# Sixteen experts in another order, with the listed experts' results added in the last step

**Profiler page.** One profiled execution on the slowest core, in us unless ns is written; L12 is line 12 of the kernel. 1 busy time (PEld: TensorE's weight loads), 2 busy tenths in 40 slices (PEclk: granted clock), 3 DMA queues, 4 the chain that ended last, 5 costly groups with the idle time before them and its releaser, 6 DMA issues.

```text
span 1628.6 us, 23144 instructions
## 1 busy us (share of the span) xinstructions
PE 1462.8 (90%) x9442; PEld 1184.8 (73%) x9442; DVE 918.2 (56%) x1263; ACT 671.4 (41%) x870; POOL 252.6 (16%) x311
## 2 busy tenths in 40 slices
PE   3999989797678889999869989999999899999997
PEld 2679876475568867656537877689998776899986
DVE  3668556746556867444124975664445656554555
ACT  5324314452223452344113445554443755534344
POOL 0013371230214103111102930000000000000000
PEclk8999999897678988999999999999999999999999
DMA  9778710010331833999997544335545443354541
GB/s 349 277 252 294 175 39 1 7 24 7 91 80 55 318 104 139 350 377 344 396 396 272 180 163 155 132 113 204 181 181 206 156 156 122 125 184 179 206 176 58
DMA packets 152731, 294.15 MB, mean 181 GB/s; under 512 B 33671, under 2 KB 36878, under 8 KB 152625
## 3 DMA queue, kind: packets, MB, share of 16 engines
q1 hardware_dynamic: 136016, 270.50, 46.7%
q0 software_dynamic: 6672, 18.63, 3.6%
q10 hardware_dynamic: 9936, 3.54, 0.8%
HBM read 283.15 MB, written 9.49 MB: 180 GB/s over the span
## 4 chain that ended last, share of the span: by engine, by line
PE 67%; DVE 11%; ACT 6%; issue 5%; DMA 5%; DVEq 2%; ACTq 1%; POOL 1%; PEld 1%; POOLq 0%; SPq 0%; PEldq 0%
PE psum L220 17%; PE psum L222 16%; PE psum L221 16%; DMA raw<-in_moe_w_dram 3%; PE psum L2727 2%; DVE macc L298 1%; DVE w_low L190 1%; ACT w_high L185 1%; DVE w_low L2546 1%; DVE w_low L208 1%; PE psum L2661 1%; PE psum L817 1%; ACT w_high L2536 1%; DVEq L297 1%; PE psum L1606 1%
## 5 line engine op out<-in xcount | busy, mean ns | idle before, releaser
L190 DVE TENSOR_TENSOR w_low<-raw,w_high 128x4096 fp32r<-128x4096 f32 (+1 forms) x56 | 247.6, 4422 | 211.1 <-ACT w_high L185 209.5
L185 ACT ACTIVATE w_high<-raw 128x4096 fp32r<-128x4096 f32 (+1 forms) x59 | 213.1, 3611 | 146.0 <-DMA raw<-in_w_up_dram 84.4
L222 PE MATMUL psum<-actA_high,w_low 128*128 128x256 f32 x512 | 144.9, 283 | 0.0
L221 PE MATMUL psum<-actA_low,w_high 128*128 128x256 f32 x512 | 144.9, 283 | 0.0
L220 PE MATMUL psum<-actA_high,w_high 128*128 128x256 f32 x512 | 144.8, 283 | 0.0
L220 PE MATMUL psum<-w_high,act_high 128*128 128x512 f32 x304 | 122.6, 403 | 18.7 <-DVE act_low L457 7.9
L2546 DVE TENSOR_TENSOR w_low<-raw,w_high 128x2048 fp32r<-128x2048 f32 x42 | 96.2, 2316 | 68.0 <-ACT w_high L2536 67.8
L221 PE MATMUL psum<-w_low,act_high 128*128 128x512 f32 x304 | 120.2, 395 | 0.0
L222 PE MATMUL psum<-w_high,act_low 128*128 128x512 f32 x304 | 120.2, 395 | 0.0
L220 PE MATMUL psum<-w_high,ff_high 128*128 128x512 f32 x256 | 100.0, 390 | 0.0
L221 PE MATMUL psum<-w_low,ff_high 128*128 128x512 f32 x256 | 99.8, 390 | 0.0
(11 more groups left out here) (589 smaller groups left out, 3268.6 us busy)
## 6 DMA issues: line engine op xcount, KB each, us to landing
raw<-in_moe_w_dram SPq DMA_DIRECT2D x90, 1024.0 KB, 7.9
raw<-in_w_in_dram SPq DMA_DIRECT2D x20, 2048.0 KB, 8.7
raw<-in_w_up_dram SPq DMA_DIRECT2D x16, 2048.0 KB, 7.9
raw<-in_w_down_dram SPq DMA_DIRECT2D x16, 2048.0 KB, 7.8
modw<-in_mod_w_dram SPq DMA_DIRECT2D x12, 2048.0 KB, 12.0
raw<-in_w_out_dram SPq DMA_DIRECT2D x5, 2048.0 KB, 7.8
raw<-in_w_gate_dram SPq DMA_DIRECT2D x4, 2048.0 KB, 7.7
raw<-in_moe_w_dram SPq DMA_DIRECT2D x3, 2048.0 KB, 9.1
```

Source lines behind the costliest of these rows:

```text
L185: act.activation(WH[n % NSLOT][:, 0:elems], RAW[n % NSLOT][:, 0:elems], ACT.Copy).then_inc(s_wh, 1)
L190: dve.tensor_tensor(WL[n % NSLOT][:, 0:elems], RAW[n % NSLOT][:, 0:elems], WH[n % NSLOT][:, 0:elems].bitcast(F32), ALU.subtract).then_inc( ...
L221: pe.matmul(o, aH, wL, start=False, stop=False)
L222: return pe.matmul(o, aL, wH, start=False, stop=stop)
```

**Starting point.**

| what | value |
|---|---|
| median of 3 runs | 1627.23 us (1626.73 to 1629.83) |
| profiled execution, its own time | 1630.36 us |
| profiled execution, span | 1628.6 us |
| PE busy | 1462.8 us (90%) |
| DVE busy | 918.2 us (56%) |
| ACT busy | 671.4 us (41%) |
| DMA, mean over the span | 181 GB/s |
| chain that ended last | PE 67%, DVE 11%, ACT 6%, issue 5%, DMA 5% |

**Task.**

```python
def moe(h, router_w, router_bias, w1, w3, w2):
    ...
    gate = jnp.sum(jax.nn.one_hot(top_idx, N_EXPERTS, dtype=f) * wts[..., None], axis=1).astype(t.dtype)
    out = jnp.zeros_like(t)
    for e in range(N_EXPERTS):          # 16 experts, top 2 of each token
        hid = jax.nn.silu(t @ w1[e]) * (t @ w3[e])
        out = out + gate[:, e:e + 1] * (hid @ w2[e])
    return out.reshape(shp)
...
x = x + m_x[5] * moe(h2_x, router_w, router_bias, moe_w1[l], moe_w3[l], moe_w2[l])
```

**Modification.** The order of the ranks changes: full experts now stand at steps 0, 5, 10 and 15, large lists at 1, 3, 7 and 12, small lists elsewhere. The groups of lists that are gathered together follow the order. A full expert in the middle is added to `accm` like step 0, without the factor `mg5`; since its banks are also those of the gathers, TensorE waits for the gathers' copies (`copied`). The collected rows, the factor and the residual are done per token tile in the last step, and the constants of the second block (masks, angles, sines) are made at later steps.

```diff
-    PLACES = (15, 3, 9, 4, 11, 5, 14, 6, 10, 12, 13, 7, 8, 2, 1, 0)
+    PLACES = (15, 3, 9, 4, 11, 2, 14, 5, 10, 12, 1, 13, 6, 7, 8, 0)
...
-    GROUPS = ((1,), (2, 4, 6), (3,), (5,), (7,), (8, 9, 10), (11, 12))
-    GATHERED_AT = {1: 2, 3: 3, 5: 4, 6: 5, 8: 6}
+    GROUPS = ((1,), (2, 4, 6), (3,), (7,), (8, 9, 11), (12,), (13, 14))
+    GATHERED_AT = {1: 2, 3: 3, 6: 4, 7: 5, 9: 6}
...
+    def copied(pe, i):
+
+        g = max([1] + [g for at, g in GATHERED_AT.items() if at < i])
+        pe.wait_ge(X["gaA"], since("gaA", banks_before(g + 1) // 2))
+        pe.wait_ge(X["gaV"], since("gaV", banks_before(g + 1) // 2))
...
-            if i == E - 6:
+            if i == E - 3:
                 const2_iota(pool)
...
+        elif i > 0:
+            copied(pe, i - 1)
         inner_tensor(pe, i, n_w1(i), 0, after=after)
...
             pe.wait_ge(X["acc"], since("acc", i))
+            if not listed(i):
+                copied(pe, i)
...
-            if i == E - 4:
-                const2_scalar(act)
+        rows_scalar(act, E - 2)
         both_high(act, n_w2(E - 1))
         split_high(act, NB)
         for t in range(NT):
             act.wait_ge(X["hT"], since("hT", turned(E - 1) + t + 1))
             act.activation(hidH[:, :, P * t:P * (t + 1)], bank3(2 + t), ACT.Copy).then_inc(M["hH2"], 1)
+        const2_scalar(act)
         split_high(act, NB + 1)
...
-    def scaled_vector(dve, i):
...
-    def into_residual(dve):
...
-    def collect_vector(dve):
-
-        dve.wait_ge(X["coll"], since("coll", 16 * TOPK * NT))
+    def collect_vector(dve, t):
+
         for c in range(TOPK):
-            for t in range(NT):
-                m = NT * c + t
...
+            m = NT * c + t
+            dve.scalar_tensor_tensor(out=accm[:, t, :], in0=coll[:, m, :], scalar=gsel[:, m:m + 1],
+                                     in1=accm[:, t, :], op0=ALU.mult, op1=ALU.add)
             dve.drain()
+
+    def residual_vector(dve, t):
+
+        dve.tensor_tensor(accm[:, t, :], accm[:, t, :], mg5[:, :], ALU.mult)
+        dve.drain()
+        dve.tensor_tensor(xres[:, t, :], xres[:, t, :], accm[:, t, :], ALU.add)
+        dve.drain()
...
             if i > 1 and not listed(i - 1):
-                scaled_vector(dve, i - 1)
+                dense_vector(dve, i - 1)
...
-            if i == E - 2:
-                into_residual(dve)
...
-            if i == E - 3:
-                collect_vector(dve)
-                dve.wait_ge(M["v2_in"], 32)
-                for t in range(NT):
-                    dve.tensor_tensor(accm[:, t, :], accm[:, t, :], mg5[:, :], ALU.mult)
-                dve.drain()
-                into_residual(dve)
...
-        both_low(dve, n_w2(E - 1))
-        scaled_vector(dve, E - 2)
-        into_residual(dve)
+        low_half(dve, n_w2(E - 1), 0)
         dve.wait_ge(M["silu"], E)
         dve.wait_ge(X["u"], since("u", 1))
         last_product(dve, 0)
+        low_half(dve, n_w2(E - 1), 1)
         dve.wait_ge(M["hH2"], larger_before(E))
         last_hidden(dve, 0)
         dve.wait_ge(s_wdone, n_w3(E - 1) + 1)
         last_product(dve, 1)
         low_part(dve, NB, 0, 4)
-        low_part(dve, NB, 1, 4)
+        dve.wait_ge(X["coll"], since("coll", 16 * TOPK * NT))
+        dve.wait_ge(M["v2_in"], 32)
+        collect_vector(dve, 0)
         dve.wait_ge(M["hH2"], larger_before(E) + 1)
         last_hidden(dve, 1)
-        low_part(dve, NB, 2, 4)
-        low_part(dve, NB, 3, 4)
+        residual_vector(dve, 0)
         dve.wait_ge(B["gcol"], 1)
         last_vector(dve, 0, 0)
         last_vector(dve, 0, 1)
+        for i in range(1, 4):
+            low_part(dve, NB, i, 4)
         turn_vector(dve, 0, 0, 0, 0)
         turn_vector(dve, 0, 0, 0, 1)
+        collect_vector(dve, 1)
+        residual_vector(dve, 1)
         last_vector(dve, 1, 0)
         last_vector(dve, 1, 1)
...
-    CONST2 = {E - 6: (counts_vector, masks_vector), E - 5: (angles_vector,)}
+    CONST2 = {E - 3: (counts_vector, masks_vector), E - 2: (angles_vector,)}
```

More of the change, by code:

```diff
@@ L2952, in gate_of @@
         return gate[:, t, 0:1] if i == 0 else gater[:, t, place(i):place(i) + 1]
-    def scaled_vector(dve, i):
-        dve.wait_ge(s_wdone, n_w2(i) + 1)
-        for t in range(NT):
[L2958 to L2961, removed]
-    def into_residual(dve):
-        dve.tensor_tensor(xres[:, :, :], xres[:, :, :], accm[:, :, :], ALU.add)
-        dve.drain()
     def dense_vector(dve, i):
@@ L2977, in dense_vector @@
         dve.drain().then_inc(X["acc"], 1)
-    def collect_vector(dve):
-        dve.wait_ge(X["coll"], since("coll", 16 * TOPK * NT))
+    def collect_vector(dve, t):
         for c in range(TOPK):
-            for t in range(NT):
-                m = NT * c + t
-                dve.scalar_tensor_tensor(out=accm[:, t, :], in0=coll[:, m, :], scalar=gsel[:, m:m + 1],
-                                         in1=accm[:, t, :], op0=ALU.mult, op1=ALU.add)
+            m = NT * c + t
+            dve.scalar_tensor_tensor(out=accm[:, t, :], in0=coll[:, m, :], scalar=gsel[:, m:m + 1],
+                                     in1=accm[:, t, :], op0=ALU.mult, op1=ALU.add)
             dve.drain()
+    def residual_vector(dve, t):
[3 more added lines that the diff above has]
+        dve.drain()
     def moe_vector(dve):
```

**Effect.** The edit cost 1.2% of the run time.

The kernel became slower: 1650.93 us (median of 4 runs, 1639.89 to 1655.14) against 1628.53 us (4 runs). The ratio to before is 1.0119, 95% interval 1.0089 to 1.0148. The profiled execution took 1654.76 us with a span of 1653.0 us, 24.4 us more than the span before.

A forecast was written before the change was run, and what follows sets the result against it. The prediction took transfers to bound the expert stage among short lists and TensorE in full experts. Overlapping them gains 25 us, the longer tail costs 8, so 17 us less: 1610 us, range 1596 to 1622.

The forecast's parts named there:

- The gain of 25 us from mixing full experts with short lists: Expert stage: full experts 5 and 10 run while short lists' weights stream; expert 14 ends at 902 us instead of 927.
- the rate of the loads among short lists: Weight loads in the expert stage: 6.3 MB an expert at 394 GB/s, 15.9 us; expert 15's panel split possible at 879 us.
- added only 9 us: Expert 15's first panel: allowance for loads stopping under full experts with three panel slots, moving its split from 879 to 888 us.
- The end of expert 14 before: Old kernel, late expert stage: taken as 11.3 us (48 matmuls) ahead of 938.7, so 927 us.
- The load of 7.67 us behind them: End of the expert stage: load of the next layer's panel after expert 15's third panel, said to stay.
- The tail's 8 us: End of the expert stage: collected rows' additions, scaling and residual, an estimated 11 us of VectorE, partly in waits; 8 us charged.
- The price of a small list, 6 us: TensorE work of one short list in the expert stage, estimated at 6 us against 34 us for a full expert.
- The way to the other side: Slots fill under each full expert, loads stand still 13 us twice, expert 14 ends near 927: 1635 us; chance of slower 0.08.

**Why the prediction was wrong.**

It forecast 1610 us, 17 us faster; the kernel became slower, 1650.93 against 1628.53 us (ratio 1.0119). The main cause is the new last step: the last short list now runs right before the last full expert, so its rows are stored, collected and added in the chain that ends the stage. From the product of step 15's first tile to the last panel split that TensorE waits for (the tail), the kernel before took 23.3 us and the changed one 40.5 us, 17.2 of the 24.4 us that the profiled executions differ by. The expected gain, which should have outweighed this, did not appear.

- **The gain of 25 us from mixing full experts with short lists: missed.** The forecast took the rate of the loads among short lists, 15.9 us an expert (16.0 by 6.3 MB at 394 GB/s), as going on under the full experts, and added only 9 us "because three panel slots let the loads stop now and then under a full expert". That is the step that failed. Step 15's first panel was split at 916.6 us, not at 888: 37 us over the transfer rate, not 9. Some 4 us of that arose before the product of step 1. While the full experts of steps 5 and 10 ran, the DMA share was 0.73 over 45 us and 0.74 over 51 us, so the loads stood still for some 12 and 13 us (estimates from these shares). From the product of step 1 to that of step 15 the old order took 284.3 us and the new one 282.5, both at a DMA share of 0.89. With half of the TensorE work of the two full experts in the middle left out (34 us), that stretch fell by 26 us and the DMA share rose to 0.97: the full experts' time had stood in the open. What held the loads was a slot: in the 45 us around step 5 the queue that issues them waited 32.5 us for the matmuls of panels that run in three passes, which are the ones that release its slots. Another number of slots wasn't tried, so that more of them would give the gain is not shown.
- **The end of expert 14 before was misread.** The forecast put it at 927 us, 48 matmuls ahead of 938.7, and set 902 against it. Those 48 matmuls read the hidden values: they are expert 14's own third panel, so 927 is where they start and 938.5 is the end. The load of 7.67 us behind them, which the forecast put after expert 15's third panel, also follows expert 14's. By its own steps the gain would have been some 36 us, not 25. Measured, TensorE finished step 14 at 938.7 us with the change, so there was none of it.
- **The tail's 8 us: about right for what it counted, and it left a term out.** It counted the additions. With the rows of the last list collected a step earlier (step 13's rows stored a second time in their place) the tail was 29.1 us, 5.8 over before, and the kernel 12 us by its ratio; with the new last step under the old order the tail was 31.7 us, 8.3 over, and the kernel 9 us. What was not in the sum is that the rows now come late: 11.4 us more, of which VectorE's wait for the collect is 9.7. With it the second tile's hidden values waited too, since they stand behind the collected rows in VectorE's order; TensorE waited 8.6 us for them.
- **A term not thought of: the clock after the pauses.** After the last split the rest of the kernel took 5.4 us longer (665.3 against 659.9), although TensorE's and VectorE's work there is unchanged (GpSimd, which makes masks later than before, was busy 20.8 us there against 10.2). TensorE had waited 5.3 us for that split, behind the additions of the second tile; its granted clock was 0.50, the lower of its two levels, in the last 3 us of that wait, and it restarted with 0.43 us a matmul where 0.24 is its pace, still at 0.50; from 1000 to 1004 us it was 1.00. For some 14 matmuls that is about 3 us, an estimate; the remainder is not explained. The Trainium skill, "TensorE: Matmul & The Clock Gate", Part 1: The HAM clock gate, says that an idle TensorE falls back to 1.2 GHz from 2.4. The trace agrees in the granted clock, and 0.43 to 0.24 is near that factor. The late rows are not the cause of this part: with the rows collected a step earlier TensorE restarted at 0.80 and 0.43 us a matmul as well, and the rest was 4.3 us longer.
- **The price of a small list, 6 us, was half of what it is.** The chain before shows 16 of its matmuls in 1.88 us, and a list has 64 of them and 16 of twice the length, 11.3 us. Whether it decided was not cleanly tested: with every second of these matmuls left out the stretch moved by +1.0 us in the old order and -3.9 us in the new one, but the granted clock fell with them, to 0.88 and 0.92.
- **The way to the other side was the right one.** It said that the slots fill, that the loads stand still about 13 us under each full expert, that expert 14 ends as before, and that the end would be 1635 us. The windows give 12 and 13 us, and expert 14 ended within 0.3 us of before. The time was worse than that because of the late rows and the clock. Its chance, 0.08, was too small: that a full expert holds the loads back could be expected from the kernel before, where the DMA share was 0.46 to 0.58 beside busy full experts, though with three of them in a row this does not yet price a single one.

The Trainium skill, "Perfetto Trace Analysis", Optimization Strategy, says that a kernel whose most contended engine changes over time may gain by interleaving its regimes. Here the interleaving itself gave 1.8 us in 284.

One piece is not put down to the change: 3.6 us were lost before the product of step 1, where the order is the same, at a granted clock of 0.74 from 645 to 665 us (1.00 before). Another kernel with the new order, in which only some masks were made later, reached that product at 656.9 us, 4.2 us earlier than the kernel before, so this point moves by as much from one execution to another.

**What to carry to other kernels.**

Here most of a full expert's work did not hide under transfers, with three slots for panels: before you count on mixing two regimes, look at the DMA share while the compute-heavy step runs, not at the sum of both. When steps change places, follow each result to its last reader: a store, a collect and an addition that were hidden behind two steps become a chain when the producer moves next to the end. And a new wait near the end can be paid twice: here TensorE restarted at half clock behind it, for about 3 us more.

**What the runs showed of the hardware that was not expected.**

Half of the matmuls took the same time. In the old order with every second matmul of the small lists left out, the granted clock at 825 to 845 us was 0.59, a mean over its two levels, where it had been 1.00 with the full work. TensorE was busy 13.36 us there with 53 matmuls, and 14.76 us with 106 before; this is the row of the kernel with fewer:

```profile
825.00:845.00 20.00, 13.36 (x53) 4.83 (x54) 0.85 (x2) 1.58 (x3) 2.12 (x4) 0.59 1.05 394
```

The chain shows it too. Between two loads it holds 16 matmuls of a list before,

```profile
814.66 1.96 PE psum L2727 x16
```

and 8 in the kernel with fewer:

```profile
815.23 1.99 PE psum L2727 x8
```

Loads filled that window in both kernels (DMA share 1.05), so what the lower clock cost is the saving in these pieces. Over the whole stretch the mean clock was 0.88 against 0.99, and the kernel took 1.0023 times the time of before.
